# Retention's output projection as seven half-size block products, and half of the mix weights split ahead in a buffer of their own

### What does this kernel compute?

```
o_ret  = from_chunks(head_layernorm(o_ret)) * silu(r_g)      # 1024 tokens x 2048
y_gla  = o_gla @ w_gla_out                                   # 1024x1024 @ 1024x1024
y_ret  = o_ret @ w_ret_out                                   # 1024x2048 @ 2048x1024
merged = sigmoid(a_gla) * y_gla + sigmoid(a_ret) * y_ret
x      = x + rmsnorm(merged @ w_mix_out, ln_post_mix)        # then the ConvFFN
```

### What does the change do?

y_ret is now computed as a 2x2 block product by the Strassen-Winograd scheme. The two factors are the weights X (2048 inner rows by 1024 columns, cut in 2x2 blocks of 1024 by 512) and the activations Y (2048 by 1024 tokens, cut in 2x2 blocks of 1024 by 512 tokens). Seven products of blocks are computed in the order 1, 5, 6, 7, 3, 2, 4 (`RET_ORDER`), each in 8 steps, one for each 128 rows of the inner dimension, so there are 56 steps. A step has 4 output tiles x 3 matmuls = 12 matmuls. 56 x 12 = 672 matmuls stand where 768 stood.

For products 5, 6, 7 and 3 the weight block is a sum or difference of blocks (`yr_x_sum`, DVE), and for products 5, 6, 7 and 4 the activation block is (`yr_y_sum`, DVE, two tiles at once). Each operand of each product is split anew: the weights' high part by ACT (`yr_x_high`) and their low part by DVE (`yr_x_low`), the activations' high part by ACT (`yr_y_high`) and their low part by POOL (`yr_y_low`). The raw activations stay in four buffers of 2 MB (y_11, y_12, y_22, and y_21 in act_f), loaded once; the weights are read for each product, in pieces of 512 contiguous bytes, 256 or 512 KB for a step, through the ring of four. The finished products are added up in `y_acc` (act_f), the first two by ACT copies (`yr_copies`), the rest by DVE (`yr_evict`). The merging (L2465 and L2468 before) is now two DVE instructions that read SBUF only (`y_merge`), ten of its sixteen pieces placed at steps 37 to 55, the rest behind the loop.

Of the mix weights, four slabs are now loaded into mw_raw while y_ret still runs, and POOL splits them at the even steps from 40 to 54 (`y_pool`), one half (high or low) at each. The other four are loaded into the ring behind the last step's weights.

Some semaphores of the early stages are merged to free numbers (`ANGLE_STEPS`, z_soft, lr_out); these are waits of the same order.

```
+RET_ORDER = (1, 5, 6, 7, 3, 2, 4)
+RET_STEPS = len(RET_ORDER) * KT
...
+            y_11 = sb(s, "y_11", (P, KT, HALF))
...
+            with ExitStack() as s2:
+                mw_raw = sb(s2, "mw_raw", (P, RING, D))
...
+        MERGED_AT = (37, 39, 41, 43, 45, 47, 49, 51, 53, 55)
...
+        YR_Y_SUMS_AT = {4: (5, 0), 5: (5, 2), 6: (5, 4), 7: (5, 6), 11: (6, 0), 13: (6, 2), 15: (6, 4), 17: (6, 6),
+                        18: (7, 0), 19: (7, 2), 20: (7, 4), 21: (7, 6), 27: (4, 0), 29: (4, 2), 31: (4, 4), 33: (4, 6)}
...
+        def yr_x_load(sp, s):
+            if s < RING:
+                sp.wait_ge(sem["slab_ready"], SL_YRET + s - RING + 1)
+            else:
+                sp.wait_ge(sem["yx_lo"], s - RING + 1)
...
+            sp.dma_start(w_raw[:, j, 0:rows * P].rearrange("p (c n) -> p c n", n=P),
+                         w_stream[RET_STREAM:RET_STREAM + 2 * KT, :, k * P:(k + 1) * P][slabs, :, :]
+                         .rearrange("c p n -> p c n")).then_inc(raw_in[j], 16)
...
+        def yr_x_high(act, s):
+            i, k = yr_step(s)
+            if i in (5, 6, 7, 3):
+                act.wait_ge(sem["yx_sum"], yr_x_sums(i, k))
+            else:
+                yr_x_landed(act, s)
+            yr_done(act, s - RING)
+            nc.scalar.activation(yr_x_part(w_hi, s).rearrange("p (c n) -> p c n", n=P), yr_x(s), ACT.Copy
+                                 ).then_inc(sem["yx_hi"], 1)
...
+        def yr_y_low(pool, s):
+            pool.wait_ge(sem["a_hi"], 2 * KT + s + 1)
+            nc.gpsimd.tensor_tensor(yr_y_part(w_lo, s), yr_y(s), yr_y_part(w_hi, s).bitcast(F32), ALU.subtract
+                                    ).then_inc(sem["slab_ready"], 1)
...
         def y_sp(sp):
...
+            for r in range(RING):
+                sp.wait_ge(sem["yx_lo"], RET_STEPS - RING + r + 1)
+                n = SL_MIX + r
+                sp.dma_start(w_raw[:, n % RING, :], w_stream[MIX_STREAM + RING + r, :, :]).then_inc(raw_in[n % RING], 16)
+            for j in range(RING):
+                sp.wait_ge(y_st[j], 16 * PROJ_STORES + 16 * 2 * KT // RING)
+            mix_raw_load(sp, 0)
+            for m in range(8, 12):
+                y_store(sp, KT + m)
+                y_half_loads(sp, m + 2)
...
         def y_act(act):
...
+            for s in range(RING, RET_STEPS):
+                yr_y_high(act, s)
+                yr_x_high(act, s)
+                yr_copies(act, s)
+                if s in MERGED_AT:
+                    y_sigmoid(act, KT + MERGED_AT.index(s))
+            y_sigmoid(act, KT + 10)
+            y_sigmoid(act, KT + 11)
+            mix_hi(act, 0)
...
         def y_dve(dve):
...
+            for s in range(RING, RET_STEPS):
+                if s + 1 < RET_STEPS:
+                    yr_x_sum(dve, s + 1)
+                yr_x_low(dve, s)
+                if s in YR_Y_SUMS_AT:
+                    yr_y_sum(dve, *YR_Y_SUMS_AT[s])
+                yr_evictions(dve, s)
+                if s in MERGED_AT:
+                    y_merge(dve, MERGED_AT.index(s))
+            y_merge(dve, 10)
+            y_merge(dve, 11)
+            mix_lo(dve, 0)
...
+        def y_pool(pool):
...
+            for s in range(RET_STEPS):
+                yr_y_low(pool, s)
+                if s >= 40 and s % 2 == 0:
+                    mix_part((s - 40) // 4, s % 4 == 2)
...
         def y_pe(pe):
...
+            for s in range(RET_STEPS):
+                r, k = divmod(s, KT)
+                pe.wait_ge(sem["slab_ready"], SL_YRET + s + 1)
+                pe.wait_ge(sem["yx_lo"], s + 1)
+                for c in range(4):
+                    if k == 0:
+                        bank_free(r, c)
+                    cols = slice(c * P, (c + 1) * P)
+                    last = product3(yr_bank(r, c), yr_x_part(w_hi, s)[:, cols], yr_x_part(w_lo, s)[:, cols],
+                                    yr_y_part(w_hi, s), yr_y_part(w_lo, s), k == 0, k == KT - 1)
+                last.then_inc(sem["mm_half"], 2)
```

More of the change, by code:

```diff
@@ L411, in build @@
         d_out = act_f[0][:, :].rearrange("p (t n) -> p t n", t=NT)
+        y_acc = act_f[0][:, :].rearrange("p (c n) -> p c n", c=KT)
+        y_21, y_t = [act_f[1][:, i * KT * HALF:(i + 1) * KT * HALF].rearrange("p (k n) -> p k n", k=KT) for i in range(2)]
         def act_block(i):
@@ L457, in build @@
         side_stored = [sem[f"side_st{j}"] for j in range(SIDE_SLOTS)]
-        a_in = [sem[f"rows_in{j}"] for j in range(RING)]
+        y_part_in = [sem[f"rows_in{j}"] for j in range(RING)]
         y_ins = [sem[f"gate_in{j}"] for j in range(RING)]
@@ new lines, in yr_x_sum @@
+        def yr_x_sum(dve, s):
+            i, k = yr_step(s)
+            if i not in (5, 6, 7, 3):
+                return
+            yr_x_landed(dve, s)
+            if i == 5:
+                o, a, b, op = yr_s(k), yr_x_raw(s), yr_x_raw(s, 1), ALU.add
+            elif i == 6:
+                dve.wait_ge(sem["yx_lo"], yr_at(5, k) + 1)
+                o, a, b, op = yr_s(k), yr_s(k), yr_x_raw(s), ALU.subtract
+            elif i == 7:
+                o, a, b, op = yr_x_raw(s), yr_x_raw(s), yr_x_raw(s, 1), ALU.subtract
+            else:
+                dve.wait_ge(sem["yx_sum"], yr_x_sums(6, k))
+                o, a, b, op = yr_x_raw(s), yr_x_raw(s), yr_s(k), ALU.subtract
+            nc.vector.tensor_tensor(o, a, b, op).then_inc(sem["yx_sum"], 1)
@@ new lines, in build, with yr_acc, yr_copies @@
+        EARLY, LATE = slice(0, HALF), slice(HALF, SEQ)
+        def yr_acc(m, q, cols):
+            return y_acc[:, 4 * m + 2 * q:4 * m + 2 * q + 2, cols]
+        def yr_copies(act, s):
+            q, odd = divmod((s - RING) % KT, 2)
+            r = (s - RING) // KT - 1
+            if r not in (0, 1) or q >= 2 or odd:
+                return
+            yr_done(act, KT * (r + 1) - 1)
+            nc.scalar.activation(yr_acc(1, q, EARLY) if r else yr_acc(0, q, LATE), yr_banks(r, q), ACT.Copy
+                                 ).then_inc(sem["yr_copy"], 1)
@@ L2394, in y_sp, with yr_evictions @@
+        def yr_evictions(dve, s):
+            q, odd = divmod((s - RING) % KT, 2)
+            r = (s - RING) // KT - 1
+            if r >= 2 and q < 2 and not odd:
+                yr_evict(dve, r, q)
         def y_sp(sp):
@@ L2397, in y_sp @@
                     y_gate_load(sp, k + 1)
-                mixed_load(sp, 16 + 2 * k)
-                mixed_load(sp, 16 + 2 * k + 1)
-                if k:
+                if k == 0:
+                    stream_load(sp, SL_YGLA + 7)
+                    for b in range(2):
+                        sp.wait_ge(r_ogst[b], 8 * RS)
+                    sp.wait_ge(sem["r_rope"], 2 * RS)
+                    sp.wait_ge(sem["r_qd"], RS)
+                    for i in range(3):
+                        yr_y_load(sp, i)
+                else:
@@ L2423, in y_sp @@
+            for m in range(12, 14):
+                y_store(sp, KT + m)
+                y_half_loads(sp, m + 2)
+            mix_raw_load(sp, 1)
+            for m in range(14, 16):
+                y_store(sp, KT + m)
             for j in range(RING):
                 sp.wait_ge(y_st[j], 16 * PROJ_STORES + 16 * 3 * KT // RING)
-            stream_load(sp, SL_MIX + 7)
         def y_sigmoid(act, s):
@@ new lines, in y_dve, with mix_part @@
+            mix_lo(dve, 0)
+            for q in range(2):
+                yr_evict(dve, 6, q)
+                y_merge(dve, 12 + 2 * q)
+                y_merge(dve, 13 + 2 * q)
+        def y_pool(pool):
+            def mix_part(w, low):
+                if low:
+                    pool.wait_ge(sem["mw_split"], 2 * w + 1)
+                    nc.gpsimd.tensor_tensor(mw_lo[:, w, :], mw_raw[:, w, :], mw_hi[:, w, :].bitcast(F32), ALU.subtract
+                                            ).then_inc(sem["mw_split"], 1)
+                else:
+                    pool.wait_ge(sem["small_in"], 16 * (7 + RING))
+                    nc.gpsimd.tensor_tensor(mw_hi[:, w, :], mw_raw[:, w, :], zero_col[:, :].to_broadcast((P, D)), ALU.add
+                                            ).then_inc(sem["mw_split"], 1)
+            for s in range(RET_STEPS):
+                yr_y_low(pool, s)
+                if s >= 40 and s % 2 == 0:
+                    mix_part((s - 40) // 4, s % 4 == 2)
@@ L2595, in mix_sp @@
             for g in range(MG):
[L2596 removed]
+                if g and g + 1 < MG:
                     mix_raw_load(sp, g + 1)
```

426 lines of the change are left out of this document (249 added, 177 removed).

### Where does the old version spend its time?

How to read it: one execution, slowest core, us unless ns; L and a number is a source line. 1 busy time by engine, 2 the same in 40 slices (tenths; PEclk the granted TensorE clock), 3 DMA queues, 4 the chain that set the end, 5 groups by cost and what they waited for, 6 DMA issues and landing times. The chain is left out here.

```text
span 2209.0 us, 28865 instructions
## 1 busy us (share of the span) xinstructions
PE 2165.7 (98%) x10778; PEld 1782.2 (81%) x10778; DVE 1277.6 (58%) x1629; ACT 715.5 (32%) x1159; POOL 1442.7 (65%) x958
## 2 busy tenths in 40 slices
PE   8999999999999999999999999999999999999998
PEld 7888888889987788877776888878777888887887
DVE  6422222222272677768888334325768777779988
ACT  4323333322122322212223211114544444435445
POOL 5787777776654666578774468880789999972000
PEclk9999999999999999999999999999999999999999
DMA  4233333332237344366656666743222222247463
GB/s 180 90 114 108 111 107 115 115 115 96 96 124 246 106 136 132 111 191 184 183 161 215 221 210 215 234 163 112 78 90 80 82 85 85 82 158 251 163 224 137
DMA packets 182521, 314.95 MB, mean 143 GB/s; under 512 B 12976, under 2 KB 93232, under 8 KB 182384
## 3 DMA queue, kind: packets, MB, share of 16 engines
q1 hardware_dynamic: 182240, 313.05, 42.9%
q10 hardware_dynamic: 144, 0.07, 0.0%
HBM read 222.89 MB, written 90.18 MB: 142 GB/s over the span
## 5 line engine op out<-in xcount | busy, mean ns | idle before, releaser
L466 PE MATMUL psum<-act_hi,w_hi 128*128 128x512 f32 x1232 | 489.6, 397 | 2.4 <-POOL w_lo L3506 1.2
L468 PE MATMUL psum<-act_hi,w_lo 128*128 128x512 f32 x1232 | 481.3, 391 | 0.0
L467 PE MATMUL psum<-act_lo,w_hi 128*128 128x512 f32 x1232 | 481.0, 390 | 0.0
L466 PEld LDWEIGHTS psum<-act_hi,w_hi 128*128 128x128 f32 x1232 | 232.0, 188 | 51.7 <-POOL w_lo L3506 2.5
L468 PEld LDWEIGHTS psum<-act_hi,w_lo 128*128 128x128 f32 x1232 | 231.7, 188 | 49.8
L467 PEld LDWEIGHTS psum<-act_lo,w_hi 128*128 128x128 f32 x1232 | 232.1, 188 | 45.9
L500 POOL TENSOR_TENSOR w_hi<-w_raw,zero_col 128x1024 fp32r<-128x1024 f32 x53 | 109.5, 2067 | 135.9 <-PE psum L468 122.8
L1109 POOL TENSOR_TENSOR w_lo<-w_raw,w_hi 128x512 fp32r<-128x512 f32 x88 | 115.6, 1314 | 70.6 <-ACT w_hi L1067 70.6
L503 POOL TENSOR_TENSOR w_lo<-w_raw,w_hi 128x1024 fp32r<-128x1024 f32 x53 | 142.9, 2697 | 4.2
L466 PE MATMUL psum<-w_hi,act_hi 128*128 128x512 f32 (+1 forms) x384 | 139.7, 364 | 1.8 <-POOL w_lo L503 1.5
L468 PE MATMUL psum<-w_hi,act_lo 128*128 128x512 f32 (+1 forms) x384 | 139.3, 363 | 0.0
(11 more groups left out here) (368 smaller groups left out, 5005.8 us busy)
## 6 DMA issues: line engine op xcount, KB each, us to landing
w_raw<-in_w_stream SPq DMA_DIRECT2D x181, 512.0 KB, 4.3
proj_scratch<-stage SPq DMA_DIRECT2D x44, 512.0 KB, 5.1
r_x<-proj_scratch SPq DMA_DIRECT2D x64, 256.0 KB, 3.9
w_raw<-ffn_scratch SPq DMA_DIRECT2D x55, 256.0 KB, 2.7
value_scratch<-stage SPq DMA_DIRECT2D x24, 512.0 KB, 3.5
ffn_scratch<-u_lin_v SPq DMA_DIRECT2D x22, 512.0 KB, 5.7
w_raw<-ffn_scratch SPq DMA_DIRECT2D x22, 512.0 KB, 4.5
proj_scratch<-side_out SPq DMA_DIRECT2D x40, 256.0 KB, 3.1
```

Source lines behind the costliest of these rows:

```text
L466: nc.tensor.matmul(o, s_hi, m_hi, start=start, stop=False)
L467: nc.tensor.matmul(o, s_hi, m_lo, start=False, stop=False)
L468: return nc.tensor.matmul(o, s_lo, m_hi, start=False, stop=stop)
```

### How long did it take before?

| what | value |
|---|---|
| median of 3 runs | 2210.7 us |
| the profiled execution | 2210.87 us, its span 2209.0 us |
| PE busy over the span | 2165.7 us (98%), 10778 matmuls |
| DVE, ACT, POOL busy | 1277.6, 715.5, 1442.7 us |
| mean granted TensorE clock | 0.997 of full speed |
| y_gla's last part and y_ret on PE | about 1215 to 1460 us |
| mix on PE | about 1461 to 1556 us |

### Did it help?

New time over old: 1.0059, so slower.

The changed kernel takes 2224.5 us (median of 4 runs, 2222.1 to 2226.1) against 2211.4 us for the kernel before on the same chip (4 runs): a ratio of 1.0059, 95% interval 1.0042 to 1.0076. The forecast was 2216, range 2196 to 2226. The direction and the mechanism were right. The loss is +13.1 us where +5.3 was forecast, so the sizes were too small: 2224.5 lies 1.5 us inside the stated range, and outside the 2209 to 2223 that the prediction gave its own forecast.

A forecast was written before the change was run, and what follows sets the result against it. PE, busy 98% of the span, was taken to bound the kernel. The terms, -21.8 - 1.3 + 14.0 + 12.2 + 2.2 = +5.3 us on the profiled 2210.87 us, gave 2216 us, range 2196 to 2226.

The forecast's parts named there:

- Terms 1 and 2: y_ret: 96 fewer matmuls, -21.8 us; mix: PE's wait for POOL's last weights goes, -1.3 us.
- Term 3: y_ret: DVE falls 20.1 us behind, partly hidden by the weight slots; PE waits +14.0 us, bounds 6.6 to 19.7.
- The price of a hold: y_ret: each 512-column POOL instruction costs DVE 1.08 us when DVE's instruction has two SBUF inputs.
- the ring: y_ret: the four weight slots let DVE run ahead, hiding 6.1 us of its delay from PE.
- The first item of the count: y_ret, steps 4 to 7: DVE needs 11.3 us against 10.9, so falls +0.4 us behind.
- Term 4: Seam from y_ret to mix: PE waits for m_raw's load and split behind late merges, +12.2 us, bounds 7 and 15.
- the first rival: y_ret: the four slots hide DVE's delays, PE loses nothing there; -16 us, 2195, chance 0.22.
- no second wait: Mix group 1: input ready about 31 us after DVE's last low part, wanted at 37, so PE does not wait again.
- Term 5: Start of mix: PE's clock falls to half after the seam's wait, +2.2 us, ends 0 and 3.4.
- The ring covers DVE: y_ret: POOL's low parts mostly fall in DVE's gaps, DVE never too late; -16 us, 2195, chance 0.22.
- Loads late as well: y_ret: 512-byte weight loads also land late, with larger waits, seam and clock loss; +15 us, 2226, chance 0.16.
- Only the long POOL instructions: y_ret: only these hurt, DVE falls 12.7 us behind, PE waits 6.6; -3.8 us, 2207, chance 0.20.

The follow-up runs named there:

- e1: The changed kernel with POOL's low part of the activations cut from 512 to 32 columns in all 56 steps of y_ret; 2202.6 us, ratio 0.9956.
- e3: The changed kernel with each step's weights loaded from one slab in runs of 2 or 4 KB instead of 512 bytes; 2223.0 us, ratio 1.0051.
- e2: The changed kernel with POOL's eight halves of mix weights moved from steps 40 to 54 to behind the last step; 2217.0 us, ratio 1.0027.
- e4: The changed kernel with the seam to mix reordered, m_raw of group 0 loaded and split ahead of the last merges' work; 2221.8 us, ratio 1.0042.
- e11: The changed kernel with mix's groups 0 and 1 split earlier, third later, mix-weight halves behind y_ret (high ACT, low DVE); 2202.1 us, ratio 0.9956.

### Why the prediction came out as it did

**Terms 1 and 2** held: 96 matmuls, 21.8 us, and no row for POOL's last mix weights.

**Term 3** forecast 14.0 us and 17.7 were measured, inside its bounds (6.6 to 19.7). The price of a hold was right (1.08 forecast, 1.10 in the timeline). So was the ring: in e1 DVE's low part of step 20, whose first matmul starts at 1339.63, ends at 1333.6, 6.0 us ahead (forecast 6.1):

```profile
1332.92 0.69 DVE L2496 TENSOR_TENSOR w_lo<-y_s,w_hi 128x512 fp32r<-128x512 f32 x1
```
```profile
1339.63 0.39 PE L475 MATMUL psum<-w_hi 128*128 128x512 f32 x1
```

The first item of the count failed, "steps 4 to 7: +0.4". After, the same distance is 5.1 us at step 6, 2.0 at step 8 and 2.0 again at step 16, where product 6 begins; in e1 it is 6.0, 3.9 and 6.0. So product 5 took nothing, as forecast, and two thirds of the ring were spent ahead of it. DVE's timeline between the low parts of the steps 6 and 8 shows on what. It lasts 8.5 us (1297.56 to 1306.10) where two steps of PE have 5.4: 4.9 of DVE's own work, 1.1 us of hold for each of two instructions, and a wait of 1.52 us for the first weights of product 5:

```profile
1300.22 0.69 DVE L2480 TENSOR_TENSOR y_s<-w_raw 128x512 f32<-128x512 f32 x1 [1.52 <-DMA w_raw<-in_w_stream]
...
1301.43 2.32 DVE L2521 TENSOR_TENSOR act_f<-y 128x1024 f32<-128x1024 f32 x1
1303.67 1.82 DVE L2480 TENSOR_TENSOR y_s<-w_raw 128x512 f32<-128x512 f32 x1
```

In e1 DVE waits 2.77 us for the same load and wins it back within product 5, where it has time to spare; here it has none, so what was lost stays lost. The wait alone doesn't explain it: e3 waits 0.70 us there and is at 2.3 at step 16 all the same. How the 4.0 us divide between wait and holds was not tested. By product, DVE's fall behind (idle of PE and what the ring lost) is 4.0 in the first two, then 1.3, 4.5, 2.1, 5.0 and 6.6: 23.5 against my 20.1, where the first item alone was short by 3.6. The 5.8 each for products 2 and 4 were near, and 3.5 for product 7 was one short. e2 shows the mix halves' part: 11.2 us, the clock's 1.7 included.

**Term 4** forecast +12.2 and +14.6 were measured. The chain was the one described: 17.9 us from DVE's last low part (1455.16) to the end of m_raw's (1473.09), where I had 15.3. The mis-sized steps are the merges: piece 9 "until 2.3" took until 5.1, since both its instructions were held (2.38 and 2.73), and m_raw's low part stood behind pieces 10 and 11 (until 1470.9), which I had not counted as ahead of it. The lower bound of 7 ("DVE is not behind") was wrong: e1 has a DVE that is not behind and 14.5 us. Its chain starts earlier and takes longer, 21.8 us (1429.95 to 1451.74): SP issues piece 10's loads at 1432, they land at 1440.3, and three of the four instructions that merge the pieces 10 and 11 take 2.4 to 2.7 us beside POOL. The same error is in the first rival's 2195: with its y_ret the kernel takes 2202.6.

The second half of term 4, "no second wait", was true only because group 0 was 15 us late. e4 to e11 show the seam as three links, one for each group of mix up to the transposition of group 0, each a merge, a store, a load and a split. Taking one away shows the next: a gap of 15.3 us turned into one of 12.7 ahead of group 1, and that into 3.2 and 6.6 (from start to start). The seven pieces left to merge when the last low part is done (9 to 15), where the kernel before had one behind its last matmul, stand at its head.

**Term 5** forecast +2.2 and 3.8 were measured, above its bounds' end of 3.4. At the seam the low clock lasted 17.0 us, of which PE worked 4.16: 2.1 lost, the mean that I took and not the upper end. Behind a wait of 2.7 us in product 2 it fell as well and cost another 1.7. I had one fall and there were two. By the rule of the Trainium skill (TensorE: Matmul & The Clock Gate, Part 1), that an idle engine falls back to the lower clock, the fall at the seam was certain, and the trace agrees: 0.50 in 1460.30 to 1477.30.

**The rivals.** The ring covers DVE: only with POOL's operand cut to 32 columns (e1), and even then the seam stays. Loads late as well: excluded by e3; its time, 2226, lay near to the result by the size of its other terms alone. Only the long POOL instructions: e2 shows that they are 11.2 of the 19.4 us lost in y_ret, not the whole. The terms as measured sum to -21.8 - 1.3 + 17.7 + 14.6 + 3.8 = +13.0: of the 7.7 us that the forecast lacked, 3.7 are term 3's, 2.4 term 4's and 1.6 term 5's.
